# Contracting 104 rows instead of 32 in the rope product of an attention maximum pass

### Which function is being tuned?

```python
def block(args):
    qn_b, qr_b = args
    s = (jnp.einsum('bqhd,bkhd->bhqk', qn_b, k_nope)
         + jnp.einsum('bqhr,bkr->bhqk', qr_b, k_rope)) * ATTN_SCALE
    p = jax.nn.softmax(s.astype(jnp.float32), axis=-1).astype(v.dtype)
    return jnp.einsum('bhqk,bkhd->bqhd', p, v)
```

### What was edited?

The rope product of the maximum pass, and that of its context part, take all 104 rows of `qr` and `krT`. The copy `qr_ctx` grows from 32 to 104 rows, and both it and the first product wait for the two writes that put zeros and ones into the last 8 rows at the kernel's start. The score that is reduced to the maximum gains the two cross products of high and low parts, and a product of zeros and ones.

```diff
-    qc_ctx, qr_ctx = sb("qc_ctx", [P, H * COWN], F32R), sb("qr_ctx", [ROPE, H * COWN], F32R)
+    qc_ctx, qr_ctx = sb("qc_ctx", [P, H * COWN], F32R), sb("qr_ctx", [STACK, H * COWN], F32R)
...
                 dve.wait_ge(qr_set, 12)
-                nc.vector.tensor_copy(qr_ctx[:, :].rearrange("p (h n) -> p h n", h=H), qr[0:ROPE, :, OWN:N].bitcast(F32)).then_inc(ctx_put, 1)
+                dve.wait_ge(rows_set, 2)
+                nc.vector.tensor_copy(qr_ctx[:, :].rearrange("p (h n) -> p h n", h=H), qr[:, :, OWN:N].bitcast(F32)).then_inc(ctx_put, 1)
...
                     pe.wait_ge(t_lo, len(TURNS))
+                    pe.wait_ge(rows_set, 2)
...
                     mm(out, qc[0][:, h, 0:OWN], keysT[0][:, cut], start=True, stop=False)
-                    op = mm(out, qr[0:ROPE, h, 0:OWN], krT[0:ROPE, cut], start=False, stop=True)
+                    op = mm(out, qr[:, h, 0:OWN], krT[:, cut], start=False, stop=True)
...
-                mm(bank[2][:, 0:P], qr_ctx[:, :], krT[0:ROPE, LKEY:KEYS], start=False, stop=True).then_inc(m_filled, 1)
+                mm(bank[2][:, 0:P], qr_ctx[:, :], krT[:, LKEY:KEYS], start=False, stop=True).then_inc(m_filled, 1)
```

### What does the profiler show before the change?

One profiled execution on the slowest core, in us unless ns is written; L12 is line 12 of the kernel. 1 busy time (PEld: TensorE's weight loads), 2 busy tenths in 40 slices (PEclk: granted clock), 3 DMA queues, 4 the chain that ended last, 5 costly groups with the idle time before them and its releaser, 6 DMA issues.

```text
span 337.8 us, 5477 instructions; the slowest of 8 cores (330.4 to 337.8 us)
## 1 busy us (share of the span) xinstructions
PE 319.4 (95%) x2264; PEld 270.4 (80%) x2264; DVE 141.7 (42%) x283; ACT 58.7 (17%) x146; POOL 48.9 (14%) x80
## 2 busy tenths in 40 slices
PE   5898999979999999999969999999999999999993
PEld 4477899948964346766649989999999999999992
DVE  3009438764543324399975342233033123300033
ACT  1011325333700000332310201000000000001023
POOL 0003020353044000134550230000000000000000
PEclk9599999959995555999989999999999999999996
DMA  6999999999743230343525364999999999998201
GB/s 148 315 320 353 326 308 332 345 319 336 273 160 115 89 123 6 120 124 124 169 83 149 111 245 144 316 299 327 336 296 301 330 321 294 319 334 286 90 3 70
DMA packets 22337, 76.51 MB, mean 227 GB/s; under 512 B 3096, under 2 KB 4392, under 8 KB 21928
## 3 DMA queue, kind: packets, MB, share of 16 engines
q1 hardware_dynamic: 22312, 76.16, 68.9%
HBM read 75.47 MB, written 0.68 MB: 225 GB/s over the span
## 4 chain that ended last, share of the span: by engine, by line
issue 44%; PE 41%; DVE 9%; DMA 3%; ACT 1%; SPq 0%; POOL 0%; POOLq 0%; DVEq 0%; ACTq 0%
PE bank L891 6%; PE bank L899 5%; PE bank L1064 4%; PE bank L1063 4%; DVE w_qu_then_tokens L646 4%; PE bank L945 4%; DMA ring<-in_w_ada 3%; PE bank L1150 3%; PE bank L1028 3%; PE bank L1160 2%; PE bank L912 2%; PE bank L1008 1%; DVE wg_kv_then_sums L660 1%; DVE sq_then_pool L588 1%; PE bank L1042 1%
## 5 line engine op out<-in xcount | busy, mean ns | idle before, releaser
L1188 PE MATMUL bank<-w_qu_then_tokens,ring 128*128 128x144 f32 x512 | 68.1, 286 | 0.7 <-POOL w_qu_then_tokens L462 0.4
L1188 PEld LDWEIGHTS bank<-w_qu_then_tokens,ring 128*128 128x128 f32 x512 | 64.8, 190 | 1.0 <-POOL w_qu_then_tokens L462 0.6
L1150 PE MATMUL bank<-wg_kv_then_sums,ring 128*128 128x144 f32 x480 | 63.7, 286 | 0.0
L1150 PEld LDWEIGHTS bank<-wg_kv_then_sums,ring 128*128 128x128 f32 x480 | 60.8, 190 | 0.0
L863 DVE TENSOR_TENSOR wg_kv_then_sums<-sq_then_pool 128x144 f32<-128x144 f32 x32 | 9.9, 308 | 92.0 <-ACT sq_then_pool L576 83.2
L576 ACT ACTIVATE sq_then_pool<-bank 128x144 f32<-128x144 f32 x32 | 9.3, 290 | 117.7 <-PE bank L1188 117.7
L891 PE MATMUL bank<-ring,silu 128*32 128x256 f32 x256 | 24.5, 503 | 3.5 <-DMA ring<-in_w_ada 3.5
L899 PE MATMUL bank<-ones 128*128 128x128 f32 x142 | 25.0, 330 | 1.4 <-POOL q_r L428 1.4
L899 PEld LDWEIGHTS bank<-ones 128*128 128x128 f32 x142 | 21.5, 232 | 5.6 <-issue 4.1
L646 DVE SCALAR_TENSOR_TENSOR w_qu_then_tokens<-ring,w_qb_then_gain 128x1024 f32<-128x1024 f32 x16 | 24.6, 1535 | 0.6
L945 PE MATMUL bank<-wg_kv_then_sums,x_then_p 128*128 128x160 f32 x144 | 21.4, 302 | 1.4 <-DVE wg_kv_then_sums L660 1.4
(11 more groups left out here) (167 smaller groups left out, 364.0 us busy)
## 6 DMA issues: line engine op xcount, KB each, us to landing
ring<-in_w SPq DMA_DIRECT2D x64, 512.0 KB, 5.4
ring<-in_w_ada SPq DMA_DIRECT2D x32, 512.0 KB, 15.6
ring<-in_w_gate SPq DMA_DIRECT2D x16, 512.0 KB, 4.7
x_then_p<-in_x SPq DMA_DIRECT2D x9, 512.0 KB, 17.6
ring<-in_w_o SPq DMA_DIRECT2D x8, 512.0 KB, 3.6
w_qu_then_tokens<-in_w_u SPq DMA_DIRECT2D x1, 2048.0 KB, 20.2
w_qu_then_tokens<-in_w_q SPq DMA_DIRECT2D x1, 1024.0 KB, 17.0
w_qb_then_gain<-in_w_qb SPq DMA_DIRECT2D x1, 1024.0 KB, 12.8
```

The lines of the kernel that those rows point to most:

```text
L1150: op = mm(acc(i, d), w[:, d * P:(d + 1) * P], moving, start=first and any(held[0] == d for _, held in ACC[i]), stop=False, skip_group_chec ...
L1188: op = mm(bank[HIDDEN[f % 4]][:, 0:N], w[:, c * P:(c + 1) * P], h2[:, c, :], start=c == 0, stop=c == DC - 1)
```

### What were the times without the change?

| what | value |
|---|---|
| time, median of 3 | 338.05 us (337.47 to 339.17) |
| profiled execution's own time | 339.57 us |
| its span, slowest core (core 7) | 337.8 us |
| spans of the other cores | 330.4 to 335.5 us |
| TensorE / VectorE busy | 95% / 42% of the span |
| first product of the maximum pass, core 7 | at 96.38 us |
| its context product (L1070), core 7 | at 129.18 us |
| granted TensorE clock, 98 to 130 us, all cores | 0.50 to 0.53 |

### What did the forecast say?

TensorE was taken to bound the maximum pass: 6 x 1.8 + 2 x 1.5 = 13.8 us in place of 32.8, a gain of 19 us, plus about 2.5 us behind it. Forecast 317 us, 311 to 326 in 8 of 10 cases.

### Faster or slower?

New time over old: 0.940, so faster.

| | before | after |
|---|---|---|
| time, median of 4 | 337.76 us | 317.56 us |
| ratio, 95% interval | | 0.940 (0.934 to 0.945) |
| span of the slowest core in the profile | 337.8 us (core 7) | 316.1 us (core 0) |
| maximum pass: first product to context product | 96.38 to 129.18, 32.80 us | 95.17 to 108.62, 13.45 us |
| context product to first score product | 129.18 to 134.46, 5.28 us | 108.62 to 111.46, 2.84 us |

A forecast was written before the change was run, and what follows sets the result against it.

The forecast's parts named there:

- The step that a load stands in the open because 32 and 128 rows alternate: Maximum pass: alternating 32 and 128 rows exposes each weight load, 0.2 to 0.3 us a product; 104 rows would hide it.
- The time of a product with its load hidden: Maximum pass with 104 rows: a product estimated at 0.20 us at 2.4 GHz, 0.34 us at 1.2 GHz.
- The last two heads at VectorE's pace: End of the maximum pass: heads 6 and 7, without a weight block, take some 1.5 us each.
- The clock: Maximum pass: TensorE's granted clock, mostly 0.50 before, should stay up with 104 rows, giving a pass of 13.8 us.
- a branch of 22 us for the pass if it fell all the same: Maximum pass at the low clock: a head costs 3.05 us, the pass about 22 us, and the gain is 10 us.
- denser work on more rows: Maximum pass and the 5 us behind it: the reason given why the clock should stay up; no separate size for the pass.
- The gain forecast behind the pass: The 5 us behind the maximum pass, at 1.2 GHz before, would gain about 2.5 us from the higher clock.
- That nothing later takes the gain back: After the pass: VectorE's gate products start earlier by as much, weights arriving at 290 GB/s; nothing later should cost the gain.
- The strongest opposite case: Maximum pass: exposed load and low clock unrelated to rows, wider operands only add work, 339.5 us; slower was given 0.02.

### Why the prediction came out right

The forecast was 317 us within 311 to 326, and the kernel took 317.56 us, from 337.76.

The main cause of the outcome: the kernel before alternates products of 32 and of 128 rows in the maximum pass, the approximate scores of eight heads. Each of the 48 products there waited for its own weight load (0.37 us at 2.4 GHz in place of 0.18), and TensorE's clock fell to 1.2 GHz, where a product took 0.61 us. With 104 rows both ended, and the pass went from 32.80 to 13.45 us on the slowest core. The size of each part is shown by the kernel before with 64 rows in place of 32. Its products kept their 0.37 us, but the clock stayed up, and its pass took 20.96 us on a core where it stayed up to the end. So of the 19.35 us in the pass, 7.5 are the loads, counted at full clock, and 11.8 the lower clock. On the six cores of before that had a pass of some 31.1 us the clock's part is about 10. Another 2.4 us came from the stretch behind the pass, which now runs at full clock.

- **The step that a load stands in the open because 32 and 128 rows alternate** was read from a remainder: a product's time in the chain of waits less its streaming time was 0.2 to 0.3 us, the size of a weight load. It held. With 32 rows kept and the order alone changed, three products of 128 rows and then three of 32, a group of three took 0.71 us, one exposed load and two hidden ones. With 64 rows the products stayed at 0.37 us, with 96 rows they took 0.18. The Trainium skill says in TensorEngine Tiling (Array Packing), section Key Properties, that "Changing tiling mode (not just tile) drains the TensorE", and its section Available Configurations lists settings of 32, 64 and 128 rows. This case's traces agree: each change leaves a load of 0.19 to 0.20 us in the open at full clock.
- **The time of a product with its load hidden**, estimated at 0.20 us, was 0.17 to 0.18. Yet a head took 1.82 us where 1.8 was forecast, because a term was left out that made up for it: the first product behind a weight block, whose stationary tiles are 32 columns wide, still took 0.37 us. The two misses, 0.15 and 0.2 us a head, cancelled by luck.
- **The last two heads at VectorE's pace**, 3.0 us forecast: from the start of the seventh head at 105.92 to the context product at 108.62 us were 2.70 us. They are the seventh head's products and then its reduction, 1.37 us. The context product waits for this reduction and not for the last one, so the two heads cost less than two reductions and a margin.
- **The clock** was the open step, with a branch of 22 us for the pass if it fell all the same. It stayed at 1.00. The reason given, "denser work on more rows", names two things, and the runs show that either one alone puts the fall off. With 64 rows and nothing else changed the clock held for some 20 us or longer, against 3 to 6 us with 32, and with 32 rows and 24 more products of 128 rows for 23 us or longer. With 32 rows and most loads hidden by order it held through the whole pass of 14.7 us. The pass of after lasts only 13.45 us, so how long 104 rows would hold the clock in a longer one is not shown. The gain forecast behind the pass, about 2.5 us, came to 2.4; some 0.27 of it is the wider context product and not the clock.
- **That nothing later takes the gain back** held for VectorE's gate products, whose part of the chain starts 23.0 us earlier (121.21 against 144.20 us) and lasts as long as before. Their weights came at 314 GB/s in the fullest stretch. It did not hold for the output projection. Its first 32 products took 7.19 us on the slowest core of after against 5.86 on that of before, in a stretch of lower clock. On all cores they took 4.19 us six times and 5.86 us twice before, and 4.19 twice, 5.6 to 5.7 twice and 7.0 to 7.2 four times in after. Why the clock falls there more often was not tested. For the two slowest cores the sum is 1.2 us (the pass began earlier, which the change does not explain) + 19.35 + 2.44 - 1.3 us = 21.7 us, the difference of the spans. The 1.2 and the 1.3 us were in no term of the forecast; that they cancel is luck.

The strongest opposite case, that the low clock and the exposed loads have nothing to do with the rows, is excluded by the kernels with 64 and 96 rows: of the pass of before only the row count of the rope product was changed in them, and it took 20.95 to 21.70 us and 13.43 to 13.44 us in place of 30.94 to 33.04.

### What carries over to other kernels?

Take a product's time in the chain of waits and subtract its columns over the granted clock. A remainder as long as its weight load, beside a product of a different row count, was the sign of loads in the open here: 0.61 us less 384 columns at 1.2 GHz, 0.32 us, left 0.29 us, and the load took 0.28. Two ways out were measured. One is to fill the rows up to the neighbours' setting, if the operands are there: 96 or 104 rows did it beside 128, and 64 did not. The other is to put products of one setting next to each other: the order alone, with no wider operand, brought the pass to 14.7 us, against 13.45 with 104 rows. A TensorE that the profile shows as busy all the time can still be the one at half clock, so read the granted clock before taking busy time for work, and read it on every core: with 64 rows two of six cores kept it to the end and four did not.

### What did the runs show of the hardware that was not expected?

- TensorE was shown as busy for 4.00 of 4.00 us in stretches with a granted clock of 0.50 and in others with 1.00. The Trainium skill, in TensorE: Matmul & The Clock Gate, section What's actually happening, says that "the default state is throttled, and activity releases the throttle". The traces do not contradict it, but the profile's busy share does not tell the clock: with instructions, order and busy share the same, the clock fell 3 to 6 us into the pass with 32 rows, and after some 20 us or not at all with 64.
- Work can be added and the stretch gets shorter: 72 products with 24 of them superfluous took 25.1 to 26.1 us, 48 without them 30.9 to 33.0 us.
- A weight load of 32 rows takes as long as one of 128: 0.28 and 0.29 us at 1.2 GHz, 0.18 and 0.19 at 2.4 GHz (means of 183 and 188 ns in the kernel that groups three products of 128 rows and three of 32). The Trainium skill states this in TensorE: Matmul & The Clock Gate, section Step-by-step: what each phase is for, where the load's time goes by columns and not by rows; these numbers agree. Leaving rows out of a product saved nothing on its load.
